# At most 2 MB of weight slabs under way in the last part of a decoder trunk's stream

**Trace summary.** The page is one execution under the profiler, slowest core; times in us unless marked ns, Lnnn a source line. Parts: engine busy times, 40 slices in busy tenths (PEclk is TensorE's granted clock), DMA queues, the critical chain, the costliest instruction groups (busy, mean ns, idle before and its releaser), DMA issues.

```text
span 303.7 us, 2681 instructions; the slowest of 8 cores (301.5 to 303.7 us)
## 1 busy us (share of the span) xinstructions
PE 219.4 (72%) x870; PEld 149.2 (49%) x870; DVE 225.4 (74%) x316; ACT 149.0 (49%) x194; POOL 18.5 (6%) x29
## 2 busy tenths in 40 slices
PE   4140096697978928589986539459999989869783
PEld 1130043255353626478765428347877656536452
DVE  0668626647286678787877699799999988788875
ACT  3000335060330625447985523927998877877620
POOL 2010101000012010020003000300000000010000
PEclk9999999599895985758999958759999999999999
DMA  7999999999999999999999999999999999999941
GB/s 182 286 346 340 334 343 337 345 333 331 344 343 341 330 356 332 339 325 353 336 338 336 327 323 344 333 340 340 334 343 338 340 332 333 338 319 330 282 193 35
DMA packets 14848, 97.00 MB, mean 319 GB/s; under 512 B 1649, under 2 KB 1905, under 8 KB 4210
## 3 DMA queue, kind: packets, MB, share of 16 engines
q1 hardware_dynamic: 14832, 96.82, 95.2%
q10 hardware_dynamic: 2, 0.01, 0.0%
HBM read 96.56 MB, written 0.26 MB: 319 GB/s over the span
## 4 chain that ended last, share of the span: by engine, by line
DMA 39%; PE 23%; DVE 20%; issue 13%; SPq 2%; ACT 2%; POOL 1%; POOLq 0%; DVEq 0%; ACTq 0%
DMA raw<-in_w_in 29%; DVE w_lo L501 13%; PE bank L763 12%; DMA raw<-in_w 10%; PE bank L727 6%; PE bank L788 4%; DVE raw L464 2%; SPq L295 2%; ACT w_hi L377 1%; POOL rstd L332 1%; DVE part L576 1%; PE bank L821 1%; DVE hidden L591 0%; ACT L404 0%; DVE h_hl L507 0%
## 5 line engine op out<-in xcount | busy, mean ns | idle before, releaser
L501 DVE TENSOR_TENSOR w_lo<-raw,w_hi 128x1024 fp32r<-128x1024 f32 x117 | 140.4, 1230 | 43.5 <-ACT w_hi L377 42.8
L377 ACT ACTIVATE w_hi<-raw 128x1024 fp32r<-128x1024 f32 x117 | 120.2, 1053 | 81.2 <-DMA raw<-in_w_in 58.4
L763 PE MATMUL bank<-w_hi,h_hl 128*128 128x512 f32 x168 | 77.9, 463 | 26.2 <-DVE w_lo L501 22.9
L763 PE MATMUL bank<-w_lo,h_hl 128*128 128x512 f32 x168 | 72.0, 428 | 0.0
L464 DVE SCALAR_TENSOR_TENSOR raw<-raw,c_act 128x1024 f32<-128x1024 f32 x48 | 57.3, 1236 | 12.2 <-DMA raw<-in_w_mod 12.0
L763 PEld LDWEIGHTS bank<-w_hi,h_hl 128*128 128x128 f32 x168 | 35.1, 209 | 46.4 <-issue 21.7
L727 PE MATMUL bank<-raw,h 128*128 128x512 f32 x64 | 36.9, 741 | 24.7 <-DMA raw<-in_w_in 24.7
L763 PEld LDWEIGHTS bank<-w_lo,h_hl 128*128 128x128 f32 x168 | 35.4, 211 | 6.1 <-issue 0.2
L727 PEld LDWEIGHTS bank<-raw,h 128*128 128x128 f32 x64 | 15.1, 243 | 44.6 <-issue 39.3
L788 PEld LDWEIGHTS bank<-stack,halves 128*128 128x128 f32 x232 | 31.7, 201 | 4.7 <-ACT halves L393 2.4
L788 PE MATMUL bank<-stack,halves 128*128 128x64 f32 x232 | 31.0, 280 | 0.8 <-ACT halves L393 0.7
(11 more groups left out here) (109 smaller groups left out, 124.0 us busy)
## 6 DMA issues: line engine op xcount, KB each, us to landing
raw<-in_w SPq DMA_DIRECT2D x27, 1024.0 KB, 25.0
raw<-in_w_in SPq DMA_DIRECT2D x24, 1024.0 KB, 30.5
raw<-in_w_mod SPq DMA_DIRECT2D x22, 1024.0 KB, 28.4
raw<-in_w_p SPq DMA_DIRECT2D x6, 1024.0 KB, 30.9
raw<-in_w SPq DMA_DIRECT2D x12, 512.0 KB, 21.2
raw<-in_w_o SPq DMA_DIRECT2D x4, 1024.0 KB, 27.7
raw<-in_w_mod SPq DMA_DIRECT2D x4, 512.0 KB, 15.6
early<-in_early SPq DMA_DIRECT2D x1, 721.0 KB, 12.3
```

Of the source, the lines that this page charges most:

```text
L377: nc.scalar.activation(w_hi[:, (p - 1) % SPLIT_RING, 0:rows * NB], weight("split", b, k, rows), ACT.Copy)\
L501: nc.vector.tensor_tensor(w_lo[:, at_i, 0:rows * NB], weight("split", b, k, rows), w_hi[:, at_i, 0:rows * NB].bitcast(fp32), ALU.subtract) ...
L763: ins = nc.tensor.matmul(total[b % 2][:, :], stationary(b, k0 + k), w[:, at_i, k * NB:(k + 1) * NB], start=i == 0 and k == 0 and w is w_hi ...
```

**Starting point.**

| what | before |
| --- | --- |
| time, median of 3 runs | 305.42 us (305.23 to 306.96) |
| profiled execution: time, span of the slowest core | 305.47 us, 303.7 us |
| spans of the 8 cores | 301.5 to 303.7 us |
| PE, DVE, ACT, POOL busy | 72%, 74%, 49%, 6% |
| DMA | 97.00 MB, mean 319 GB/s |
| chain that ended last | DMA 39%, PE 23%, DVE 20%, issue 13% |

**Computes.**

```python
c_act = jax.nn.silu(c)
mod = (c_act @ w_mod[l] + b_mod[l]).reshape(bsz, N_MOD, d)      # shift1, scale1, gate1, shift2, scale2, gate2
h = modulate(rmsnorm(x, g_mix[l]), shift1, scale1)
z = h @ w_in[l]
u_a, v_a, x_b, bg_c, cg_c, h_c, gate_logits = split_cols(z)
y_a = gmlp_branch(jax.nn.gelu(u_a), jax.nn.gelu(v_a), ...) @ w_pa[l]
y_b = pool_branch(x_b, pool_w[l], pool_scale[l]) @ w_pb[l]
y_c = conv_branch(bg_c, cg_c, h_c, conv_w[l]) @ w_pc[l]
g = jax.nn.sigmoid(gate_logits).reshape(bsz, seq, N_BRANCH, d)
merged = g[:, :, 0] * y_a + g[:, :, 1] * y_b + g[:, :, 2] * y_c
x = x + gate1[:, None, :] * (merged @ w_o[l])
h = modulate(rmsnorm(x, g_ffn[l]), shift2, scale2)
ab = h @ w_13[l]                                               # 1024 x 5632
x = x + gate2[:, None, :] * ((jax.nn.silu(a) * b) @ w_2[l])     # 2816 x 1024
return rmsnorm(x, g_final)
```

**Modification.** Two constants and two helpers are added, and one wait ahead of the issue of slabs 75 to 98. `last_closed(n)` goes back from slab n as long as the slabs from there to n together hold no more than 8 row tiles (2 MB) and returns the slab in front of them; slab n is issued when that one has landed. For 1 MB slabs this is slab n - 2, for 512 KB slabs n - 4. Waits, buffers and order of all else stay.

```diff
+FIRST_CLOSE = 75
+OPEN_ROWS = 2 * KS
...
+        def slab_rows(n):
+            kind, _, _, rows = slabs[n]
+            return rows
+
+        def last_closed(n):
+
+            m = n - 1
+            under_way = slab_rows(n)
+            while under_way + slab_rows(m) <= OPEN_ROWS:
+                under_way += slab_rows(m)
+                m -= 1
+            return m
...
                 if n >= RING:
 
                     sp.wait_ge(*freed(n - RING))
+                if n >= FIRST_CLOSE:
+
+                    sp.wait_ge(*landed(*slabs[last_closed(n)][0:3]))
```

**Estimate beforehand.** The weight stream was taken to bound the kernel, so to first order nothing changes; up to 2.5 us gained at the tail less 1 to 1.5 us of idle engines gave about 1.5 us faster, 304.0 us, range 301.2 to 307.5.

**Outcome.** Slower: a run takes 1.8% more time than it did.

| what | before | after |
| --- | --- | --- |
| time, median of 6 runs | 305.84 us (305.23 to 306.96) | 311.74 us (310.31 to 312.43) |
| ratio to before | | 1.0183, 95% interval 1.0154 to 1.0211 |
| span of the slowest core | 303.7 us | 310.4 us |
| spans of the 8 cores | 301.5 to 303.7 us | 306.7 to 310.4 us |
| bytes, mean rate | 97.00 MB, 319 GB/s | 97.00 MB, 312 GB/s |

A forecast was written before the change was run, and what follows sets the result against it.

The forecast's parts named there:

- What bounds the kernel: From 260 to 275 us the weight stream bounds the kernel, with a DMA share of 0.99 at 332 GB/s.
- The engines stand apart, and the last one sets a landing: A slab lands with its slowest engine; at slab 80, 264.6 us, 4.4 us of stream behind it was already in.
- 1 MB, 3.1 us, is left in the queue, against a bare transfer of 1.9 us: Each next slab is issued with 3.1 us queued against 1.9 us transfer, so engines over 1.2 us ahead idle.
- Engines ahead go idle: Over the last 16 MB (50 us) each engine idles 2 to 3%, which costs 1 to 1.5 us.
- The tail closes up: Last modulation slabs land some 2.5 us earlier; VectorE's 1.50 us wait at 292.42 goes; up to 2.5 us gained.
- The way to the other side: Laggard changes between slabs, idle 10% of 50 us isn't made up: 308 us; chance of over 1% slower 0.20.

**Why the prediction was wrong.**

The main cause of the slowdown is that 2 MB under way is too little for these 16 engines to keep the stream at its rate; 3 MB is enough. With the limit at 2 MB for the last 24 slabs the kernel took 1.83% more (5.6 us), with 3 MB 0.10% less and with 4 MB 0.06% more, and the intervals of the last two include no difference. Held over nearly the whole stream, 2 MB cost 11.5% (median 336.79 us against 303.45) and 3 MB nothing (302.82 against 303.34).

The forecast was 304.0 us, slightly faster, in a range of 301.2 to 307.5; the time was 311.74.

- **What bounds the kernel: right.** The weight stream sets the pace where the change acts. Bytes and work stayed the same (97.00 MB in both traces), and the first sum over the last modulation block, which starts when its slab lands, came 6.65 us later, as did the end (6.7 us).
- **"The engines stand apart, and the last one sets a landing": right in kind, but booked as a gain only.** The forecast read from the bytes that the leading engines were 4.4 us of stream ahead when slab 80 landed. The trace bears that out: the 16 parts of that slab landed from 258.1 to 264.5 us, on average 4.0 us ahead of the last. The forecast left out that this distance must be paid when the queue is closed. In the changed kernel the parts of slab 73 came from 236.0 to 243.4 us, the fifteenth at 240.7, and by 241.8 us 13 of the 16 engines had brought all that was issued and ran dry. From 238 to 246 us the stream moved 156 GB/s in place of 334, 4.3 us missing. With a wait at slab 75 alone, and none after it, the kernel took 305.85 us in place of 303.45, 0.84% or 2.5 us. The Trainium skill, page "DMA: Bandwidth & Descriptors", section "Why a DMA increments its semaphore by 16 and not by 1", says that a DMA runs on up to 16 engines that finish independently, and that only the full count means that all data landed; a wait on a landing is thus a wait on the last of them. By that rule the trace agrees: the first new wait ended at 243.4 us, with the sixteenth part, and not with the fifteenth 2.7 us before.
- **"1 MB, 3.1 us, is left in the queue, against a bare transfer of 1.9 us": this is the step that failed.** The sum took the queue as nearly filled, because what was left outlasted the 1.9 us of a small lone store (128 KB), and put 1 to 1.5 us on it. With 2 MB under way over nearly the whole stream a slab took 6.8 to 7.5 us from issue to landing, where 2 MB at 337 GB/s takes 2.10e6 / 337e3 = 6.2 us. Two slabs per 7.1 us are 295 GB/s, and that is the rate the trace has from 40 to 280 us. With 3 MB over the same stretch a slab took 9.0 to 9.7 us, and 3.15e6 / 337e3 is 9.3 us: there the stream paces the landings and the wait is hidden. In the changed kernel the cost was 5.0 us of stream from 250 to 285 us. In time, what the waits after the first one add is 5.6 - 2.5 = 3.1 us, a difference between two chips. Over nearly the whole stream the price was 0.44 us per MB, which would make 7.0 us of the last 16 MB. The stream lost less, all of it before 285 us: the last half slabs came at 336 and 318 GB/s under the same limit. Why they did isn't known.
- **"Engines ahead go idle", 2 to 3% of the time: less than half of the loss.** With 2 MB from slab 11 on, the packets' time is 92.3% of 331.6 = 306.1 us per engine, against 95.2% of 303.7 = 289.1 in the kernel before and 96.0% of 301.1 = 289.1 with 3 MB. So of 27.9 us more span, 17.0 us are packets that took longer and 10.9 us are idle engines. A high DMA share is no sign of full rate: the changed kernel shows 0.97 at 292 GB/s.
- **"The tail closes up": it did, and it was the smaller term.** The forecast had up to 2.5 us; in the changed kernel the two losses come to 9.3 us and the end moved by 6.7, which leaves 2.6 us for the tail. The 16 parts of the last modulation slab landed within 1.4 us, where the kernel before had 5.5. VectorE's wait of 1.50 us for its first slab, which was to go, became 2.29 us. A gain of 2.5 us for the whole kernel never showed. With 4 MB on the last 24 slabs the parts stayed some 5 us apart on the slowest core, and the time was 1.001 of that before. With 3 MB they closed up to 2.0 us, but the slowest core paid 2.1 us of stream at the closing, and the time was 0.999. Only 3 MB from slab 11 on shows a gain whose interval excludes none, 0.3% (0.9941 to 0.9996).
- **The way to the other side was named** (an idle loss of 10% that isn't made up, 308 us) though the chance of a kernel slower by over 1% was put at 0.20 and the range ended at 307.5 us. Its size was near, (332 - 285) / 332 = 14% over the 35 us from 250 to 285. Its reason was idle engines, which the traces make the smaller part, and it left out the gap at the closing.

Open: why a packet takes longer when the queue is short, and whether the limit lies in bytes or in what is left behind at the issue. With slabs of 512 KB the same 2 MB limit cost 4.6% on top of a kernel that the smaller transfers had made 6.7% slower.

**What to carry to other kernels.**

A limit on what is under way must be held against the time from issue to landing in a queue that is as short as the limit makes it, not against a lone transfer: bytes under way divided by that time is the rate, and here 2 MB gave 295 GB/s and 3 MB the full 337. A limit that is imposed on a deep queue is paid once more at the moment it closes, when the engines ahead run dry until the last one is done: 4.3 us of stream on a core whose 16 parts landed over 7.4 us, 3.4 us on one where they landed over 3.7 (both with 2 MB). The second spread is half of the first and the loss is not, so the distance of the engines isn't all of it; the rest was not separated. Where byte counts show that the engines stand microseconds apart, ask for both signs of it: the gain at the tail that closes up, and the loss in the drain that gets it there.

**What the runs showed of the hardware that was not expected.**

- The step between 2 and 3 MB: 295 and 337 GB/s over 240 us, with the same transfers in the same order. The 4 MB limit, on the last 24 slabs, brought nothing beyond 3.
- With 2 MB under way the same packets kept each engine busy 306.1 us in place of 289.1, 5.9% longer, at a DMA share of 0.95.
- The same bytes in 512 KB transfers (26,800 packets in place of 14,848) and with an open queue took 6.7% longer, 323.49 us. A slab's 16 parts landed some 11 us apart there.
- How far apart the 16 parts of a slab land follows the depth of the queue: for the last 15 slabs, in the mean of the 8 cores, 5.9 us with the open ring, 4.1 with 4 MB, 2.2 and 2.4 with 3 MB and 1.5 with 2 MB (on different chips; on that of the 4 MB run it had been 4.6 us before the limit set in, so 4 MB closed up little). After a single drain, with the ring open again, it stayed at 1.5 us to the end, and the rate was 326 to 330 GB/s from 250 to 290 us.
